# Hybrid decoder layer on one core: the weights of two modulation groups loaded ahead of the last chunk of x, and their products between the transposes

## The chip, the cores and the metric

One core of a Trainium2 chip runs the whole program. The metric is the device time of one execution in microseconds; the median over the runs of a kernel is compared. A profile shows one execution on that core, with the five engines apart: PE (TensorE), ACT (ScalarE), DVE (VectorE), POOL (GpSimd) and SP (SyncE), which here only issues transfers.

## The reference

One layer of a decoder trunk for 1024 prompt tokens and 8 x 8 sample tokens, D_MODEL = 1024, in float32. What matters here is its opening:

```python
mod = (silu(c) @ w_ada + b_ada)[:, None, :]          # w_ada: (1024, 6144)
sh1, sc1, gt1, sh2, sc2, gt2 = split(mod, 6)
h = rmsnorm(x, g_mix) * (1 + sc1) + sh1              # x: (tokens, 1024)
z = h @ w_in                                         # then mixers, output projection, FFN
```

`c` has nine rows, one for the prompt and eight for the samples, so `mod` is a small product with a large weight. No row of `z` can be complete before every token's norm is known and `sc1` and `sh1` are there for the input rows that are multiplied.

## The kernel before

All engines run programs of their own, written out by hand, and wait on semaphores. The order within an engine is the order of the code. Activations are kept transposed (model dimension on partitions), 1088 tokens in three chunks of 384, 384 and 320 columns. Each float32 weight block is split into a high half (`w_hi`, ScalarE) and a low half (`w_lo`, VectorE), and each product is three TensorE passes (high x high, low x high, high x low), `one_pass`, line 1867.

The opening goes so. **SP** (lines 443 to 456) loads x in chunks in the order `X_CH` = 2, 0, 1, then the weights of two modulation groups (`ada_load(0)` and `ada_load(1)`, line 432, 1 MB each), then the first two blocks of `w_in` (`load`), then four more groups into the place of x tokens that are no longer needed (`ada_load_x`, line 440; it waits until TensorE has transposed that chunk and ScalarE has squared it). **TensorE** transposes x, two model tiles at a time: `turn_x(t)`, t = 0 to 11, four of them for each chunk, line 1924. **VectorE** copies each of them from PSUM to `xT` (`take_x`, line 1312). **ScalarE** squares each of nine token tiles with a sum along the row (line 945, tile index j = 0 to 8 in the order of `X_TT`), takes the root for a chunk (`col_rms`, line 920), VectorE inverts it and puts it on a diagonal (`first_rstd`, lines 1300 and 1303), TensorE spreads it over the partitions by a product with ones (`spread`, line 1946), and ScalarE copies that out (`take_rstd`, line 930).

A modulation group (256 of the 6144 columns) takes two products on TensorE: `group_product` (line 1956; eight matmuls, result copied by ScalarE's `group_rows`, line 891) and `group_turn` (line 1973; result plus bias by ScalarE's `group_mod`, line 898). Groups 0 and 1 give the scale and the shift for the first two tiles of `h`. When all norms and these are known, ScalarE splits the first weight block (`split_hi(0)`, line 857), VectorE forms the rows of `h` (`first_rows`, lines 1319 to 1342) and TensorE begins the gate block (line 2016) together with the first input block (line 1867). Groups 2 to 9 are spread between those.

Of the kernel before, what the change touches and what calls it, by code (L numbers as in the profile page):

```python
# [63 lines left out]
T_SS, T_GATE, T_L1, T_L2, T_YP, T_BP, T_BM, T_OUT, T_OUTB, T_FFN = 12, 13, 14, 42, 66, 70, 78, 86, 94, 102  # L64
T_Y = T_FFN + 6 * FT
R_CT, R_VEC, R_ADA = 0, 1, 2
# [4 lines left out]
X_CH = (2, 0, 1)  # L71
# [19 lines left out]
def ada_rounds(a):  # L91

    r = R_ADA + 2 * a
    return r, r + 1
# [17 lines left out]
def trunk(nc, x_prompt, x_sample, c_prompt, c_sample, state_pool, state_c, state_n, state_m,  # L112
# [11 lines left out]
    with top:  # L124
# [152 lines left out]
        def pair(name):  # L277
            return [sem(name + "0"), sem(name + "1")]
# [12 lines left out]
        round_full, round_free = pair("round_full"), pair("round_free")  # L291
# [41 lines left out]
        def turn(k, i=0, per=0):  # L333
            assert per % 2 == 0
            return k % 2, k // 2 + i * (per // 2)

        def wait_full(eng, sems, k, i=0, per=0, inc=1):

            slot, n = turn(k, i, per)
            eng.wait_ge(sems[slot], n * inc + inc)  # L340

        def wait_free(eng, sems, k, i=0, per=0):

            slot, n = turn(k, i, per)
            if per or n:
                eng.wait_ge(sems[slot], n)
# [69 lines left out]
        def _(sp):  # L416
            def w_cols(w, col, n=P):
                return w[:, ds(col, n)].rearrange("(k p) n -> p k n", p=P)

            def load(n, src, i=0, per=0, kt=KT):  # L420

                wait_free(sp, raw_free, n, i, per)
                sp.dma_start(raw[:, n % 2, :].rearrange("p (k n) -> p k n", k=kt), src).then_inc(raw_in[n % 2], 16)

            def ada_src(g, i=0, per=0):
                return w_cols(w_ada[0], i * (256 * per) + 256 * g, 256)

            def ada_load(a, i=0, per=0):

                ring = a if a < ADA_X.start else a - len(ADA_X)  # L430
                wait_free(sp, ada_free, ring, i, per)
                sp.dma_start(ada_w[:, ring % 2, :, :], ada_src(ADA_ORDER[a] if a < ADA0 // 2 else a, i, per)
                             ).then_inc(ada_in[ring % 2], 16)
# [9 lines left out]
            for c in X_CH:  # L443
                n = 3 * c + (3 if c < 2 else 2)
                sp.dma_start(xtok[:, 3 * c:n, :], xp[:, 3 * c:n, :]).then_inc(x_in[c], 16)
                if c == 2:
                    sp.dma_start(xtok[0:SMP, 8, :], x_sample.rearrange("b t d -> (b t) d")).then_inc(xs_in, 16)
            ada_load(0)
            ada_load(1)
            load(0, w_cols(w_in[0], GATE_COL))  # L450
            load(1, w_cols(w_in[0], 0))
            for a in ADA_X:
# [394 lines left out]
        def _(act):  # L847
# [38 lines left out]
            def ada_rows_out(r, a, i=0, per=0):  # L886

                wait_full(act, round_full, r, i, per)
                if a not in ADA_X:
                    act.sem_inc(ada_free[a % 2], 1)  # L890
                act.activation(ada_rows[:, :], bank(r, 256), ACT.Copy).then_inc(round_free[r % 2], 1)
# [17 lines left out]
            def group_rows(a):  # L909
                ada_rows_out(ada_rounds(a)[0], a)  # L910

            def group_mod(a):
                mod_out(ada_rounds(a)[1], 2 * ADA_ORDER[a])
# [12 lines left out]
            def take_rstd(pos):  # L926

                t0, t1 = CH[X_CH[pos]]
                act.wait_ge(spread_full, pos + 1)
                act.activation(rstdb[:, t0:t1], dense[:, 3 * (pos % 2) + 2, 0:t1 - t0], ACT.Copy).then_inc(rstdb_ready, 1)  # L930
                if pos == 2:
                    act.wait_ge(rstdb_ready, 3)
                    act.sem_inc(tile_free[T_SS % 2], 1)
# [3 lines left out]
            for j, tt in enumerate(X_TT):  # L937
                rows = P if tt < 8 else SMP
                if j % 3 == 0:
                    act.wait_ge(x_in[X_CH[j // 3]], 16)  # L940
                if tt == 8:
                    act.wait_ge(xs_in, 16)
                if j >= 2:
                    act.wait_ge(ssum_ready, j)
                act.activation(xjunk[0:rows, j % 2, :], xtok[0:rows, tt, :], ACT.Square,
                               accum_out=ssum[0:rows, tt:tt + 1]).then_inc(ssum_ready, 1)
                if j % 3 == 2:
                    col_rms(j // 3)
                if j in (4, 7):
                    take_rstd(j // 3 - 1)  # L950
            wait_full(act, round_free, R_VEC)
            group_rows(0)
            group_mod(0)
            group_rows(1)
            take_rstd(2)
            group_mod(1)
            split_hi(0)
            group_rows(2)
            group_mod(2)
# [900 lines left out]
        def _(pe):  # L1860
# [19 lines left out]
            def free_tile(k, i=0, per=0):  # L1880
                wait_free(pe, tile_free, k, i, per)
# [31 lines left out]
            def turn_x(t):  # L1913

                c, k = X_CH[t // 4], 2 * (t % 4)
                if t % 4 == 0:
                    pe.wait_ge(x_in[c], 16)
                    if c == 2:
                        pe.wait_ge(xs_in, 16)
                free_tile(t)  # L1920
                for a in range(2):
                    for j in range(3):
                        rows = P if 3 * c + j < 8 else SMP
                        ins = pe.transpose(dense[:, 3 * (t % 2) + a, P * j:P * j + rows],  # L1924
                                           xtok[0:rows, 3 * c + j, P * (k + a):P * (k + a) + P], ident[0:rows, 0:rows])
                ins.then_inc(tile_full[t % 2], 1)
# [12 lines left out]
            def spread(pos):  # L1939

                t0, t1 = CH[X_CH[pos]]
                pe.wait_ge(diag_ready, pos + 1)
                if pos == 2:
                    free_tile(T_SS)
                    pe.wait_ge(rstdb_ready, 1)
                ins = pe.matmul(dense[:, 3 * (pos % 2) + 2, 0:t1 - t0], ones[:, :], diag[:, t0:t1], start=True, stop=True)
                ins.then_inc(spread_full, 1)
                if pos == 2:
                    pe.wait_ge(spread_full, 3)
                    pe.sem_inc(tile_full[T_SS % 2], 1)  # L1950
# [26 lines left out]
            def group_product(a):  # L1977

                r = ada_rounds(a)[0]
                if a in ADA_X:  # L1980
                    pe.wait_ge(adax_in[a - ADA_X.start], 16)
                    take(r)
                    ada_matmuls(r, ada_x(a))
                else:
                    ada_product(r, a if a < ADA_X.start else a - len(ADA_X))

            def group_turn(a):
                ada_turn(ada_rounds(a)[1])
# [1 line left out]
            for t in range(4, 6):  # L1990
                turn_x(t)
            spread(0)
            for t in range(6, 10):
                turn_x(t)
            spread(1)
            turn_x(10)
            wait_full(pe, round_free, R_VEC)
            wait_full(pe, round_free, R_CT)
            pe.wait_ge(cT_ready, 1)
            group_product(0)  # L2000
            turn_x(11)
            group_turn(0)
            group_product(1)
            spread(2)
            group_turn(1)
            group_product(2)
            group_turn(2)
            group_product(3)
# [378 lines left out]
```

## Time and profile before

| what | value |
|---|---|
| median of three runs | 1986.21 us |
| the runs | 1984.85 to 1988.93 us |
| the profiled execution | 1987.68 us |
| its span, first to last instruction | 1985.5 us |
| its mean granted TensorE clock | 0.983 |
| TensorE busy | 1912.7 us, 96% |
| VectorE, ScalarE, GpSimd busy | 35%, 23%, 5% |

Busy time is the time in which an engine has an instruction under way. The granted clock is given as a share of full speed. The change lies in the first 40 us of the span, about its first fiftieth.

### The profile page before, as it was taken

To read this page: it belongs to the slowest core of one execution; us is meant where nothing else is said; L and a number is where in the kernel's file an instruction comes from. 1 tells how busy PE (TensorE), PEld (TensorE's weight loads), DVE (VectorE), ACT (ScalarE), POOL (GpSimd) and SP (SyncE) were. 2 spreads that over 40 slices of the span, in tenths; PEclk is the share of its full clock that TensorE was granted. 3 is DMA by queue.
4 is the path that set the end of the run, shared out by engine and by line. 5 is a ranking of instruction groups with operands and counts; after the bars stand their busy time and mean duration, and the time that the engine had idled before them with its cause. 6 is when DMAs were issued, how large, how long until landed. Compare 5 with 4: busy or idle time off the path is not lost.

```text
span 1985.5 us, 28627 instructions
## 1 busy us (share of the span) xinstructions
PE 1912.7 (96%) x11797; PEld 1847.4 (93%) x11797; DVE 698.3 (35%) x1240; ACT 450.1 (23%) x708; POOL 103.6 (5%) x217
## 2 busy tenths in 40 slices
PE   7999999999999999887899999999999999999997
PEld 5899999999999999766799999999999999999997
DVE  5311110013333333343735482343343244244236
ACT  5321211123333333412202122111111111111113
POOL 0010047010000000021000000000000000000000
PEclk9999999999999999988899999999999999999999
DMA  9653345342333333587743401111111111111102
GB/s 338 224 166 127 122 138 158 120 140 70 103 102 102 102 102 102 152 223 248 254 147 101 142 12 64 43 43 42 42 42 53 42 42 42 42 42 50 45 32 90
DMA packets 219344, 211.12 MB, mean 106 GB/s; under 512 B 13499, under 2 KB 187439, under 8 KB 219279
## 3 DMA queue, kind: packets, MB, share of 16 engines
q1 hardware_dynamic: 210093, 176.29, 29.1%
q10 hardware_dynamic: 7786, 29.57, 3.7%
q0 software_dynamic: 1408, 4.46, 0.7%
q8 instruction: 41, 0.67, 0.1%
q14 instruction: 16, 0.13, 0.0%
HBM read 156.00 MB, written 54.41 MB: 106 GB/s over the span
## 4 chain that ended last, share of the span: by engine, by line
PE 90%; DMA 4%; DVE 3%; ACT 1%; SPq 1%; issue 1%; ACTq 0%; DVEq 0%
PE dense L1867 79%; PE misc L2116 1%; PE misc L2120 1%; DMA z_scratch<-stage 1%; PE dense L2293 1%; PE misc L1956 1%; PE misc L2089 1%; DMA out_dram<-cst 1%; PE misc L2118 1%; PE dense L1924 1%; DMA out_dram<-cs 1%; SPq L587 1%; PE misc L2227 0%; PE dense L2016 0%; PE misc L2097 0%
## 5 line engine op out<-in xcount | busy, mean ns | idle before, releaser
L1867 PE MATMUL dense<-act_hi,w_hi 128*128 128x384 f32 (+1 forms) x2616 | 615.8, 342 | 11.8 <-DVE act_lo L1288 6.8
L1867 PE MATMUL dense<-act_hi,w_lo 128*128 128x384 f32 (+1 forms) x2616 | 583.1, 329 | 0.0
L1867 PE MATMUL dense<-act_lo,w_hi 128*128 128x384 f32 (+1 forms) x2616 | 583.0, 329 | 0.0
L1867 PEld LDWEIGHTS dense<-act_hi,w_hi 128*128 128x128 f32 x2616 | 451.8, 189 | 28.8 <-issue 15.6
L1867 PEld LDWEIGHTS dense<-act_hi,w_lo 128*128 128x128 f32 x2616 | 450.0, 189 | 3.0 <-issue 3.0
L1867 PEld LDWEIGHTS dense<-act_lo,w_hi 128*128 128x128 f32 x2616 | 448.9, 189 | 1.3 <-issue 1.3
L1273 DVE TENSOR_TENSOR w_lo<-raw,w_hi 128x1024 fp32r<-128x1024 f32 x131 | 160.9, 1229 | 508.7 <-ACT w_hi L857 508.6
L857 ACT ACTIVATE w_hi<-raw 128x1024 fp32r<-128x1024 f32 x132 | 139.8, 1059 | 298.3 <-PE dense L1867 287.4
L1867 PE MATMUL dense<-a_hi,w_lo 128*128 128x384 f32 (+1 forms) x480 | 106.3, 329 | 0.0
L1803 DVE SCALAR_TENSOR_TENSOR hmT<-dense,mod,hmT 128x768 f32<-128x768 f32 x80 | 81.4, 1017 | 69.3 <-PE dense L1867 68.8
L1867 PE MATMUL dense<-a_lo,w_hi 128*128 128x384 f32 (+1 forms) x480 | 105.7, 328 | 0.0
L1002 ACT ACTIVATE stage<-dense 128x768 f32<-128x768 f32 x52 | 42.1, 810 | 279.0 <-PE dense L1867 278.8
L1867 PE MATMUL dense<-a_hi,w_hi 128*128 128x384 f32 (+1 forms) x480 | 105.0, 327 | 0.0
L1787 DVE TENSOR_TENSOR a<-dense,sil 128x768 f32<-128x768 f32 x22 | 21.1, 957 | 186.0 <-PE dense L1867 186.0
L1867 PEld LDWEIGHTS dense<-a_hi,w_lo 128*128 128x128 f32 x480 | 81.8, 188 | 0.0
L1867 PEld LDWEIGHTS dense<-a_lo,w_hi 128*128 128x128 f32 x480 | 81.7, 190 | 0.0
L1867 PEld LDWEIGHTS dense<-a_hi,w_hi 128*128 128x128 f32 x480 | 81.6, 188 | 0.0
L1217 ACT ACTIVATE a_hi<-a 128x1088 fp32r<-128x1088 f32 x22 | 24.5, 1113 | 250.5 <-DVE a L1788 250.5
L1090 ACT ACTIVATE hs<-misc,cur 128x257 f32<-128x257 f32 x32 | 15.2, 476 | 196.4 <-PE misc L2116 196.4
L851 ACT ACTIVATE sil<-dense 128x768 f32<-128x768 f32 x22 | 17.9, 813 | 179.6 <-PE dense L1867 179.6
L1481 DVE SCALAR_TENSOR_TENSOR cst<-cst,cur,misc 128x257 f32<-128x257 f32 x64 | 30.8, 482 | 78.1 <-PE misc L2120 78.1
L1867 PE MATMUL dense<-act_hi,wres_hi 128*128 128x384 f32 (+1 forms) x168 | 47.9, 339 | 3.8 <-DVE act_lo L1288 3.4
(316 smaller groups left out, 1519.5 us busy)
## 6 DMA issues: line engine op xcount, KB each, us to landing
z_scratch<-stage ACTq DMA_DIRECT2D x52, 544.0 KB, 2.7
raw<-in_w_in_dram SPq DMA_DIRECT2D x53, 512.0 KB, 3.6
raw<-in_w_gate_up_dram SPq DMA_DIRECT2D x44, 512.0 KB, 3.6
ada_w<-in_w_ada_dram SPq DMA_DIRECT2D x20, 1024.0 KB, 7.0
stage<-z_scratch SPq DMA_DIRECT2D x24, 544.0 KB, 3.8
raw<-in_w_down_dram SPq DMA_DIRECT2D x22, 512.0 KB, 3.5
oin<-z_scratch SPq DMA_DIRECT2D x16, 544.0 KB, 4.4
qkv<-z_scratch SPq DMA_DIRECT2D x8, 1024.0 KB, 6.0
```

The costliest lines, as they stand in the source:

```text
L587: sp.dma_start(cs[s][:, b, :, :], state_c[0, b, h].rearrange("(p a) e -> p a e", a=2)).then_inc(states_in[s], 16)
L857: act.activation(w_of(n)[0], raw[:, n % 2, :], ACT.Copy).then_inc(hi_ready, 1)
L1002: act.activation(wide(stage[:, k % 2, :]), tile_wide(k), func)
L1217: act.activation(a_hi[:, f, :], a32[:, f, :], ACT.Copy).then_inc(ahi_ready, 1)
L1273: dve.tensor_tensor(lo, raw[:, n % 2, :], hi.bitcast(F32), ALU.subtract).then_inc(raw_free[n % 2], 1)
L1481: dve.scalar_tensor_tensor(out=cst[:, h, a, :], in0=cst[:, h, a, :], scalar=cur[:, c, 4, h:h + 1], in1=bank(r, E1), op0=ALU.mult, op1=ALU. ...
L1787: dve.tensor_tensor(wide(a32[:, f, :]), tile_wide(t), wide(sil[:, :]), ALU.mult)
L1803: dve.scalar_tensor_tensor(out=wide(x1), in0=tile_wide(t), scalar=gt[:, 0:1], in1=wide(x1), op0=ALU.mult, op1=ALU.add)
L1867: ins = pe.matmul(tile(k, c), w[:, off:off + P], x[:, xr, t0:t1], start=(first and p == 0), stop=(last and p == 2))
L1924: ins = pe.transpose(dense[:, 3 * (t % 2) + a, P * j:P * j + rows], xtok[0:rows, 3 * c + j, P * (k + a):P * (k + a) + P], ident[0:rows, 0: ...
L1956: ins = pe.matmul(misc[CR * j:CR * j + CR, r % 2, 0:256], cT[:, kk, :], w[:, kk, :], start=(kk < 4), stop=(kk >= 4))
L2089: ins = pe.transpose(bank(r)[:, P * a:P * a + P], src[:, a, :], ident[:, :])
```

## The change

SP loads the weights of groups 0 and 1 between the second chunk of x that it loads (chunk 0) and the third (chunk 1). TensorE does the products of both groups around the last four transposes, and ScalarE does its copies for both groups ahead of the squares of the third chunk.

```diff
                 if c == 2:
                     sp.dma_start(xtok[0:SMP, 8, :], x_sample.rearrange("b t d -> (b t) d")).then_inc(xs_in, 16)
-            ada_load(0)
-            ada_load(1)
+                if c == X_CH[1]:
+                    ada_load(0)
+                    ada_load(1)
...
                 if j % 3 == 2:
                     col_rms(j // 3)
-                if j in (4, 7):
-                    take_rstd(j // 3 - 1)
-            wait_full(act, round_free, R_VEC)
-            group_rows(0)
-            group_mod(0)
-            group_rows(1)
+                if j == 4:
+                    take_rstd(0)
+                if j == 5:
+                    wait_full(act, round_free, R_VEC)
+                    group_rows(0)
+                    take_rstd(1)
+                    group_mod(0)
+                    group_rows(1)
+                    group_mod(1)
             take_rstd(2)
-            group_mod(1)
             split_hi(0)
...
             spread(0)
-            for t in range(6, 10):
+            for t in range(6, 8):
                 turn_x(t)
-            spread(1)
-            turn_x(10)
             wait_full(pe, round_free, R_VEC)
             wait_full(pe, round_free, R_CT)
             pe.wait_ge(cT_ready, 1)
             group_product(0)
-            turn_x(11)
+            spread(1)
             group_turn(0)
             group_product(1)
+            turn_x(8)
+            group_turn(1)
+            for t in range(9, T_SS):
+                turn_x(t)
             spread(2)
-            group_turn(1)
             group_product(2)
```

The order on TensorE, between the eighth transpose and the products of group 2. The rows with `ident,xtok` are transposes (six for a `turn_x`), `ada_w,cT` is a `group_product` of groups 0 and 1, `sel,ada_rows` a `group_turn`, `diag,ones` a `spread`, `xtok,cT` the product of group 2. Before, where the six transposes ahead of the first row are those of `turn_x(9)`:

```order
L1946 MATMUL dense<-diag,ones 128x384
L1924 MATMUL dense<-ident,xtok 128x128 x6
L1956 MATMUL misc<-ada_w,cT 32x256 x8
L1924 MATMUL dense<-ident,xtok 128x128 x6
L1973 MATMUL misc<-sel,ada_rows 128x9 x2
L1956 MATMUL misc<-ada_w,cT 32x256 x8
L1946 MATMUL dense<-diag,ones 128x384
L1973 MATMUL misc<-sel,ada_rows 128x9 x2
L1956 MATMUL misc<-xtok,cT 32x256 x8
```

And with the change, where `turn_x(7)` is ahead of the first row:

```order
L1959 MATMUL misc<-ada_w,cT 32x256 x8
L1949 MATMUL dense<-diag,ones 128x384
L1976 MATMUL misc<-sel,ada_rows 128x9 x2
L1959 MATMUL misc<-ada_w,cT 32x256 x8
L1927 MATMUL dense<-ident,xtok 128x128 x6
L1976 MATMUL misc<-sel,ada_rows 128x9 x2
L1927 MATMUL dense<-ident,xtok 128x128 x18
L1949 MATMUL dense<-diag,ones 128x384
L1959 MATMUL misc<-xtok,cT 32x256 x8
```

Both groups now stand ahead of the last `spread`, and the third chunk's four `turn_x` stand behind the product of group 1. The lines have moved by three.

The order on ScalarE, from the roots of the second loaded chunk (`rcol`) to the first weight split (`w_hi`). The squares are the rows with `xtok`, `rstdb` is a `take_rstd`, `ada_rows` a `group_rows`, `mod` a `group_mod`. Before:

```order
L920 ACTIVATE rcol<-ssum,epsc 128x3
L945 ACTIVATE act_lo,ssum<-xtok 128x1024 x2
L930 ACTIVATE rstdb<-dense 128x384
L945 ACTIVATE act_lo,ssum<-xtok 128x1024
L920 ACTIVATE rcol<-ssum,epsc 128x3
L891 ACTIVATE ada_rows<-misc 128x256
L898 ACTIVATE mod<-misc,vec 128x9 x2
L891 ACTIVATE ada_rows<-misc 128x256
L930 ACTIVATE rstdb<-dense 128x384
L898 ACTIVATE mod<-misc,vec 128x9 x2
L857 ACTIVATE w_hi<-raw 128x1024
```

And with the change:

```order
L921 ACTIVATE rcol<-ssum,epsc 128x3
L892 ACTIVATE ada_rows<-misc 128x256
L931 ACTIVATE rstdb<-dense 128x384
L899 ACTIVATE mod<-misc,vec 128x9 x2
L892 ACTIVATE ada_rows<-misc 128x256
L899 ACTIVATE mod<-misc,vec 128x9 x2
L946 ACTIVATE act_lo,ssum<-xtok 128x1024 x3
L921 ACTIVATE rcol<-ssum,epsc 128x3
L931 ACTIVATE rstdb<-dense 128x384
L858 ACTIVATE w_hi<-raw 128x1024
```

The three squares of the third chunk now stand behind the copies of both groups, and only the last `take_rstd` is left between their root and the split. VectorE's order is the same in both.

## Rows read from the trace of the kernel before

**Rows 1.** The page: busy us, share of the span and instructions of each engine.
```profile
PE 1912.7 (96%) x11797; PEld 1847.4 (93%) x11797; DVE 698.3 (35%) x1240; ACT 450.1 (23%) x708; POOL 103.6 (5%) x217
```
**Rows 2.** The chain of waits, 0 to 110 us: start us, us, what.
```profile
38.64 1.15 DVE w_lo L1273
```
**Rows 3.** ScalarE's timeline, 21 to 34 us: start us, us, instruction [idle before <-releaser].
```profile
21.66 0.30 ACT L920 ACTIVATE rcol<-ssum,epsc 128x3 f32<-128x3 f32 x1
...
24.99 0.49 ACT L930 ACTIVATE rstdb<-dense 128x384 f32<-128x384 f32 x1 [0.96 <-PE dense L1946]
25.38 1.05 ACT L945 ACTIVATE act_lo<-xtok 128x1024 fp32r<-128x1024 f32 x1
...
26.55 0.30 ACT L920 ACTIVATE rcol<-ssum,epsc 128x3 f32<-128x3 f32 x1
...
28.75 0.43 ACT L898 ACTIVATE mod<-misc,vec 128x9 f32<-128x9 f32 x2 [0.72 <-PE misc L1973]
29.87 0.38 ACT L891 ACTIVATE ada_rows<-misc 128x256 f32<-128x256 f32 x1 [0.69 <-PE misc L1956]
31.11 0.49 ACT L930 ACTIVATE rstdb<-dense 128x384 f32<-128x384 f32 x1 [0.86 <-PE dense L1946]
32.00 0.43 ACT L898 ACTIVATE mod<-misc,vec 128x9 f32<-128x9 f32 x2 [0.40 <-PE misc L1973]
32.31 1.05 ACT L857 ACTIVATE w_hi<-raw 128x1024 fp32r<-128x1024 f32 x1
```
**Rows 4.** TensorE's timeline, 0 to 100 us, with the same columns.
```profile
19.91 2.08 PE L1924 MATMUL dense<-ident,xtok 128*128 128x128 f32 x12
...
24.04 0.91 PE L1946 MATMUL dense<-diag,ones 128*128 128x384 f32 x2
...
26.44 1.07 PE L1956 MATMUL misc<-ada_w,cT 128*32 128x256 f32 x16
...
28.15 0.57 PE L1973 MATMUL misc<-sel,ada_rows 128*128 128x9 f32 x4
28.64 1.07 PE L1956 MATMUL misc<-ada_w,cT 128*32 128x256 f32 x16
30.16 0.91 PE L1946 MATMUL dense<-diag,ones 128*128 128x384 f32 x2 [0.44 <-DVE diag L1303]
...
37.33 0.73 PE L2016 MATMUL dense<-act_hi,w_hi 128*128 128x384 f32 x3 [2.01 <-ACT act_hi L884]
39.83 1.27 PE L1867 MATMUL dense<-act_hi,w_hi 128*128 128x384 f32 x3 [1.77 <-DVE w_lo L1273]
...
44.61 1.25 PE L1956 MATMUL misc<-xtok,cT 128*32 128x256 f32 x16
...
75.40 1.66 PE L1956 MATMUL misc<-ada_w,cT 128*32 128x256 f32 x16 [2.06 <-DMA ada_w<-in_w_ada_dram]
```
**Rows 5.** VectorE's timeline: the inverse for the third chunk of x.
```profile
29.22 0.17 DVE L1300 RECIPROCAL rcol<-rcol 128x3 f32<-128x3 f32 x1
```
**Rows 6.** SP's issues and, with KB, us to landing: chunk 1, group 1, group 5.
```profile
2.59 0.76 SPq L445 DMA_DIRECT2D xtok<-in_x_prompt_dram  x1
xtok<-in_x_prompt_dram SPq DMA_DIRECT2D x1, 1536.0 KB, 12.9
3.94 8.21 SPq L432 DMA_DIRECT2D ada_w<-in_w_ada_dram  x1
ada_w<-in_w_ada_dram SPq DMA_DIRECT2D x1, 1024.0 KB, 17.5
28.80 0.53 SPq L440 DMA_DIRECT2D xtok<-in_w_ada_dram  x1
xtok<-in_w_ada_dram SPq DMA_DIRECT2D x1, 1024.0 KB, 9.0
```
**Rows 7.** Busy us by stretch: PE, PEld, DVE, ACT, POOL, then TensorE's granted clock.
```profile
35.00:40.00 5.00, 1.22 (x12) 0.64 (x5) 4.55 (x8) 3.37 (x6) 0.00 (x0) 0.82 1.09 348
40.00:45.00 5.00, 5.00 (x20) 4.42 (x24) 4.17 (x7) 0.43 (x2) 0.00 (x0) 0.50 1.14 311
```

## The prediction

> **What bounds the kernel now.** I read the page first. TensorE is busy for 96% of the span [rows 1], so outside the opening nearly all of the time is its own work, which the change neither adds to nor takes from: the same matmuls are issued in another order. What the change can win or lose is the moment at which TensorE's unbroken work begins. The chain of waits of the first 110 us says which moment that is: TensorE's first three-pass block waits for VectorE's low half of the weights, which runs at 38.64 us [rows 2], and TensorE starts on it at 39.83 [rows 4]. From there TensorE is the chain, almost alone.
>
> I then went backwards along ScalarE's timeline. That low half and the first rows of h both stand behind ScalarE's split of the first weight block, at 32.31 [rows 3]. Behind the split every step hangs on the one before it, in an order that the change leaves alone: copy of group 2, its turn, second split, copy of group 3, high halves of h. So I take the start of that split as the place to measure: what it moves by, the end moves by. Just ahead of the split stand the copy of the third chunk's norms (31.11) and the modulation of group 1 (32.00, after 0.40 of waiting for TensorE) [rows 3]. So one thing could be won: without group 1 in between, the split can follow the copy of the norms in 0.39, as the square at 25.38 follows the copy at 24.99 [rows 3], and not in 1.20.
>
> Last I asked what sets the copy of the norms: the spread on TensorE at 30.16, which waits for VectorE's diagonal [rows 4], which follows the inverse at 29.22 [rows 5]. The roots were started at 26.55 [rows 3], long before that. VectorE came to the inverse only when it had copied the last transpose. Before the change, then, the transposes hold the norms, and the squares have 2.4 us to spare (29.22 less 26.55 and the root's 0.30).
>
> **The change, part by part.** *The moved loads.* Chunk 1 lands at 2.59 + 12.9 = 15.5, group 1 at 3.94 + 17.5 = 21.4 [rows 6]. Exchanged, with the same bytes ahead of what follows, chunk 1 lands at about 21.4 and the weights of the groups before 17.5. The weights were not waited for: TensorE comes to group 0 when its program lets it. I cost the earlier weights at nothing, and the later chunk too, since its first transpose stands at 26.4 below and its first square at 28.0. That cover is 5 us; without it each microsecond of lateness would count in full.
>
> *Group 0.* Transposes 6 and 7 end at 19.91 + 2.08 = 22.0, and the product follows (1.07 long [rows 4]). ScalarE has finished the roots of chunk 0 at 21.66 + 0.30 [rows 3], so it copies the product at once, at 23.2.
>
> *Second spread.* VectorE's work ahead of it is unchanged, so it stays at 24.04 and ScalarE's copy of it at 24.99 [rows 3, 4].
>
> *Turn of group 0, group 1.* TensorE turns at 24.04 + 0.91 = 24.95. The product of group 1 starts 0.49 after the turn (28.64 less 28.15 [rows 4]), at 25.4. From a product over a six-transpose tile to the next turn it is 28.15 less 26.44 = 1.71 [rows 4]: tile 8 stands at 26.4 and the turn of group 1 at 27.1. The copy that this turn needs starts 1.23 after the product (29.87 less 28.64) and takes 0.38 [rows 3, 4], to 27.0, so it is just in time. The modulation starts 0.60 after the turn (28.75 less 28.15), at 27.7.
>
> *Squares of the third chunk.* They now begin behind that modulation, 0.31 later (32.31 less 32.00 [rows 3]), at 28.0; before, even the last of them started at 25.38. Three at 1.05 put the last at 30.1. The root starts 1.17 after the last square (26.55 less 25.38) and takes 0.30 [rows 3], to 31.6. Meanwhile tile 9 starts 0.49 after the turn, at 27.6. At 1.04 a tile (half of 2.08) tile 11 stands at 29.7. In the old order it started 1.07 after 26.44, at 27.5, and the inverse came 1.7 later; so the transposes would allow it at 31.4. The squares now come last, by 0.2, and without them the shift would be little smaller.
>
> *The new chain.* Inverse at 31.6; spread 0.94 later (30.16 less 29.22 [rows 4, 5]), 32.5; copy of the norms 0.95 later (31.11 less 30.16 [rows 3, 4]), 33.5; split 0.39 later, **33.9** against 32.31. The sum: the spread moves from 30.16 to 32.5, which loses 2.4; the step from the spread to the split shrinks from 2.15 to 1.34, which wins 0.8. Net **+1.6 us**.
>
> What is late next: SP may overwrite chunk 1 with the weights of groups 4 and 5 only after its squares, so the later of those two loads starts near 31.8 and not at 28.80. It landed at 28.80 + 9.0 = 37.8 [rows 6], and would land near 40.8. The first product that reads them stands at 44.61 [rows 4], or 46.2 with the shift. What queues behind these loads on SP (groups 6 and 7, small tables, further weights) moves by the same 3 us, and is used later still. I cost this at nothing.
>
> The joints that I carried over are rows of the same pairs of instructions, except from the root to the inverse (no row shows it free of other waits): 0 to 0.3, and I take 0, since the next steps start at once elsewhere. With the rounding, the shift lies between +1.2 and +2.0 where the clock behaves as before.
>
> **TensorE's clock.** At 35 to 40 the granted clock falls to a mean of 0.82, and at 40 to 45 it is 0.50, that is 1.2 GHz [rows 7]. Ahead of the slow blocks TensorE idled for 2.01 and then 1.77 [rows 4]. Those gaps stay, since they lie behind the split. But a new gap arises: the transposes end near 30.7 (29.7 + 1.04) and the spread starts at 32.5, 1.8 us idle where 0.44 was [rows 4]. The Trainium skill says in "TensorE: Matmul & The Clock Gate" (section on why this matters for your kernels) that idle gaps between matmul bursts send the array back to half rate. By that rule the half rate could begin at this gap; the row at 37.33 shows a gap of 2.01 whose next matmuls still took 0.73, at the full rate, so I leave the clock as it is in the forecast and keep the rule as a rival.
>
> **The rivals.** *A, slower: the clock falls at the new gap.* Then what stands between 32.5 and the split's followers runs at half rate. A group's product takes 1.66 at the half rate against 1.07 (75.40 against 28.64 [rows 4]), twice +0.59; the spread, 0.91, and the turn, 0.57, at most double. If all of it is on the path, 2.7 us, and with the shift +4.3: 1990.5. If half is hidden beside ScalarE's split, +2.9: 1989.1. It decides if the clock has fallen before 33. For it: the gap, and thin work after it. Against it: the longer gap ahead of 37.33, which cost its next matmuls nothing.
>
> *B, the half-rate stretch shrinks.* TensorE was busy all of 40 to 45 at 0.50 [rows 7]; at the full rate that work takes 2.5 less. With the shift that is -0.9: 1985.3. Nothing in the gaps behind the split speaks for it but that the clock's moment is not tied to the program.
>
> *C, the change does nothing.* The shift at the split is swallowed on the way, as the new transposes' end and the old chain lie within a few us: 1986.2. Against it: VectorE and ScalarE wait for one another from the split on, with no slack that I found.
>
> **How the numbers follow.** The profiled execution took 1987.68, so the sum against it gives 1989.3. It lies 1.47 above the median of the runs; against the median, 1986.21 + 1.6 = **1987.8 us**. Forecast 0.68, A 0.14, B 0.11, C 0.07. The low end is B, 1985.3; the high end is A's full price, 1990.5; no more than 2 in 10 is outside, most of it the runs' own spread. About 0.2%, 4.0 us, is what a measurement here can tell from no change. Only A in full goes past it: slower 0.08. No case gains so much: faster 0.03. The same: 0.89.
>
> **What would show it.** Right: the group products at about 22 and 25.4; the three squares of chunk 1 at 28 to 31 behind both modulations; the last spread at about 32.5 after an idle TensorE; the split near 33.9; the first three-pass block near 41.4, with everything behind it shifted alike. Wrong at the loads: a transpose or square that waits for chunk 1. Wrong at the squares: a spread before 31.5. Rival A: a granted clock of 0.5 before 35. Rival B: a mean clock above 0.7 in the 5 us after the first block. The whole prediction is wrong if the split comes earlier than 32.3, or if a later stage waits for a load that was pushed back.

## The result, and the profile after

| kernel | median, us | runs | lowest to highest |
|---|---|---|---|
| before | 1986.05 | 20 | 1982.23 to 1990.2 |
| changed | 1990.46 | 20 | 1985.58 to 1993.97 |

The ratio is 1.0017 with a 95% interval of 1.001 to 1.0024, that is 2.0 to 4.8 us slower and 3.4 in the middle. The forecast was 1.6 slower, in a range up to 1990.5. The sign and the place were right; the size was about half of what came. The median lies 0.04 us below the top of the range, so that it lies inside is luck as much as a matter of the sum.

The changed kernel's opening, on TensorE (start us, us, instruction, and in brackets the idle time before it with what ended it):

```profile
20.10 1.47 PE L1927 MATMUL dense<-ident,xtok 128*128 128x128 f32 x12
21.50 1.07 PE L1959 MATMUL misc<-ada_w,cT 128*32 128x256 f32 x16
23.63 0.91 PE L1949 MATMUL dense<-diag,ones 128*128 128x384 f32 x2 [1.05 <-DVE diag L1306]
...
24.82 1.07 PE L1959 MATMUL misc<-ada_w,cT 128*32 128x256 f32 x16
25.82 0.87 PE L1927 MATMUL dense<-ident,xtok 128*128 128x128 f32 x6
...
28.86 0.88 PE L1927 MATMUL dense<-ident,xtok 128*128 128x128 f32 x6 [0.18 <-DVE xT L1315]
31.98 0.91 PE L1949 MATMUL dense<-diag,ones 128*128 128x384 f32 x2 [2.24 <-DVE diag L1306]
33.20 1.56 PE L1959 MATMUL misc<-xtok,cT 128*32 128x256 f32 x16 [0.30 <-PE dense L1949]
...
36.21 1.94 PE L1959 MATMUL misc<-xtok,cT 128*32 128x256 f32 x16
39.92 1.25 PE L2020 MATMUL dense<-act_hi,w_hi 128*128 128x384 f32 x3 [1.77 <-ACT act_hi L885]
42.42 1.27 PE L1870 MATMUL dense<-act_hi,w_hi 128*128 128x384 f32 x3 [1.25 <-DVE w_lo L1276]
...
94.83 0.51 PE L1976 MATMUL misc<-sel,ada_rows 128*128 128x9 f32 x4
```

The groups' products stand at 21.5 and 24.8 and the last spread at 31.98, after 2.24 us of idling. Before, that spread stood at 30.16 with 0.44 of idling [rows 4]. The first three-pass block starts at 42.42, against 39.83 [rows 4], which is 2.59 later. The last row is a turn between the first two units of the dense stage, called "the turn" below; I use it as the point at which the opening is over. Before, it stood here:

```profile
92.48 0.51 PE L1973 MATMUL misc<-sel,ada_rows 128*128 128x9 f32 x4
```

The two differ by 94.83 - 92.48 = 2.35 us, inside the measured interval. But the two executions were not level when they came to the change. VectorE's inverse for chunk 0, the second that is loaded, waits for nothing that the change moved, and it stood at 23.11 before and at 22.69 with the change:

```profile
23.11 0.17 DVE L1300 RECIPROCAL rcol<-rcol 128x3 f32<-128x3 f32 x1
...
22.69 0.17 DVE L1303 RECIPROCAL rcol<-rcol 128x3 f32<-128x3 f32 x1
```

The transposes just ahead of it took 2.08 us in the first execution [rows 4] and 1.47 in the second (20.10 above). So the profiled execution of the changed kernel came to the change 0.42 us early. Counted from this inverse, the first block comes 3.01 later and the turn 2.77, and 2.77 is what the opening costs. ScalarE's timeline of the changed kernel shows the squares where they were expected:

```profile
27.14 0.43 ACT L899 ACTIVATE mod<-misc,vec 128x9 f32<-128x9 f32 x2 [0.72 <-PE misc L1976]
27.46 1.05 ACT L946 ACTIVATE act_lo<-xtok 128x1024 fp32r<-128x1024 f32 x1
...
30.71 0.30 ACT L921 ACTIVATE rcol<-ssum,epsc 128x3 f32<-128x3 f32 x1
32.93 0.49 ACT L931 ACTIVATE rstdb<-dense 128x384 f32<-128x384 f32 x1 [1.93 <-PE dense L1949]
33.55 1.06 ACT L858 ACTIVATE w_hi<-raw 128x1024 fp32r<-128x1024 f32 x1
```

They begin right behind the modulation of group 1, and the split starts at 33.55, against 32.31 [rows 3]: 1.24 later, or 1.66 counted from the inverse. VectorE shows what the last inverse waited for:

```profile
26.80 3.94 DVE L1315 COPY xT<-dense 128x768 f32<-128x768 f32 x4 [2.63 <-PE dense L1927]
31.04 0.18 DVE L1303 RECIPROCAL rcol<-rcol 128x3 f32<-128x3 f32 x1 [0.31 <-ACT rcol L921]
```

The copies of the transposes end 0.31 before the inverse, which waits for ScalarE's root. It stood at 29.22 before [rows 5]. And TensorE's granted clock (the third number from the right) over the same stretch, the first row for one microsecond alone:

```profile
33.00:34.00 1.00, 0.80 (x12) 0.59 (x16) 0.00 (x0) 0.87 (x2) 0.00 (x0) 0.82 1.07 379
...
30.00:35.00 5.00, 2.48 (x18) 0.89 (x18) 1.95 (x7) 2.71 (x6) 0.00 (x0) 0.86 0.63 205
35.00:40.00 5.00, 2.94 (x21) 1.63 (x21) 3.17 (x5) 3.35 (x8) 0.00 (x0) 0.50 1.09 348
40.00:45.00 5.00, 3.75 (x13) 3.29 (x14) 4.96 (x7) 1.38 (x4) 0.00 (x0) 0.50 1.09 336
45.00:50.00 5.00, 5.00 (x36) 4.02 (x35) 1.83 (x5) 1.64 (x4) 0.00 (x0) 0.77 1.14 353
```

It falls between 33 and 34, in the thin work behind the new gap, where it fell between 35 and 40 before [rows 7]. The products of groups 2 and 3 take 1.56 and 1.94, where 1.07 is a product's time at the full rate [rows 4]. That is the part that the forecast left out. The split is 1.24 late and the first block 2.59 (1.66 and 3.01 from the inverse): the difference, 1.35, arises between the two.

Chunk 1 landed as computed (SP's issue of chunk 1, and its KB and us to landing):

```profile
3.83 8.11 SPq L445 DMA_DIRECT2D xtok<-in_x_prompt_dram  x1
xtok<-in_x_prompt_dram SPq DMA_DIRECT2D x1, 1536.0 KB, 17.8
```

3.83 + 17.8 = 21.6, against 15.5 before; 21.4 was expected. Its first transpose stands at 25.82 and its first square at 27.46, so nothing waited for it, and the group products above have no DMA wait ahead of them.

The profiled execution's whole span grew by more than the opening, 1991.2 against 1985.5. The span of a single execution does not resolve 2 us: a version below whose opening is over 2 us shorter than before has a profiled span that is 3.6 longer. So the experiments are read at two places, the opening's events in the trace and the ratio of many runs.

### The profile page after: what moved, and what is told of

Its sections match the earlier page's. It is cut to its first block, busy times and chain, and to the rows that moved or that the text cites. A ratio compares the mean times of both kernels' runs of the same rounds, so it can differ in the third digit from the quotient of the medians.

```text
span 1991.2 us, 28627 instructions
## 1 busy us (share of the span) xinstructions
PE 1915.6 (96%) x11797; PEld 1848.9 (93%) x11797; DVE 698.8 (35%) x1240; ACT 450.3 (23%) x708; POOL 103.5 (5%) x217
## 4 chain that ended last, share of the span: by engine, by line
PE 89%; DMA 4%; DVE 3%; ACT 2%; SPq 1%; issue 1%; ACTq 0%; DVEq 0%
PE dense L1870 79%; PE misc L2120 1%; PE misc L2124 1%; PE misc L1959 1%; PE dense L2297 1%; DMA z_scratch<-stage 1%; PE misc L2093 1%; DMA out_dram<-cst 1%; DMA oin<-z_scratch 1%; PE misc L2122 1%; PE dense L1927 1%; DMA out_dram<-cs 1%; SPq L588 1%; PE misc L2231 0%; PE dense L2020 0%
```

## The experiments

The theory after the result: the moved loads do nothing. The new order on TensorE and ScalarE delays the last spread, because transposes and squares of chunk 1 now queue behind groups 0 and 1. And the idle gap that this leaves takes TensorE's clock to the half rate early. Rivals were the later chunk, the squares alone, and a chain behind the split that is longer for some other reason.

All times in the table are starts in us; the turn is the one at 92.48 before. The inverse is VectorE's for chunk 0, which stands ahead of every edit. It varies by 1.5 us from one execution to the next, so shifts are counted from it below wherever it matters.

| kernel | inverse | last spread | first block | turn | ratio to before, 95% interval |
|---|---|---|---|---|---|
| before | 23.11 | 30.16 | 39.83 | 92.48 | |
| changed | 22.69 | 31.98 | 42.42 | 94.83 | 1.0017 [1.001, 1.0024] |
| loads alone | 23.09 | 30.14 | 39.81 | 91.89 | 0.9994 [0.9981, 1.0007] |
| order alone | 22.96 | 32.25 | 42.85 | 95.06 | 1.002 [1.0011, 1.0029] |
| changed, gap filled | 22.71 | 32.01 | 41.09 | 94.68 | 1.0011 [1.0, 1.0021] |
| order, squares early | 23.00 | 32.50 | 43.06 | 95.32 | 1.0015 [1.0006, 1.0025] |
| before, gaps filled | 23.59 | 30.65 | 40.32 | 90.22 | 0.9995 [0.9986, 1.0005] |
| splits early | 23.54 | 30.59 | 36.06 | 89.26 | 0.9981 [0.9971, 0.9991] |
| group 0 alone | 22.47 | 28.58 | 38.57 | 90.90 | 0.9996 [0.9988, 1.0005] |
| group 0 and splits | 23.13 | 29.25 | 34.71 | 88.86 | 0.9981 [0.9971, 0.999] |
| changed, splits early | 22.08 | 31.37 | 38.88 | 89.85 | 0.9997 [0.9988, 1.0005] |

### The loads alone

```diff
             for c in X_CH:
...
-            ada_load(0)
-            ada_load(1)
+                if c == X_CH[1]:
+                    ada_load(0)
+                    ada_load(1)
```

Expected: 

> Only SP's part of the change: the weights of groups 0 and 1 ahead of chunk 1, with TensorE and ScalarE in the order of before. Theory (the loads matter nothing, the order of the work does): chunk 1 lands near 21.4 us, just as its first square (21.86) and first transpose (22.47) want it, so the first weight split starts within 0.3 us of 32.31, the first three-pass block within 0.5 of 39.83, and the time is within 0.1% of before. Rival (the later chunk is what costs): a transpose or a square waits for the chunk, and the split starts 1 us or more later, as in the changed kernel (33.55).

TensorE's timeline of this kernel:

```profile
22.45 1.65 PE L1925 MATMUL dense<-ident,xtok 128*128 128x128 f32 x12 [0.48 <-DVE xT L1313]
...
39.81 1.27 PE L1868 MATMUL dense<-act_hi,w_hi 128*128 128x384 f32 x3 [1.29 <-DVE w_lo L1274]
```

The first transposes of chunk 1 start at 22.45 and wait for VectorE, not for the chunk. The block starts where it did. The later chunk is ruled out as a cost, and the earlier weights as a gain. The turn, though, came 0.59 earlier (91.89): TensorE's granted clock was at 0.73 between 35 and 40 and at 0.58 between 40 and 45, where it was at 0.82 and 0.50 before [rows 7], so it fell and rose again about 0.8 us earlier. Spread and block had moved by no more than 0.02. So the moment of the clock differs from one execution to the next, and a difference of some tenths at the turn of two single traces shows nothing.

### The order alone

The changed kernel's TensorE and ScalarE programs, with SP's two lines put back behind the loop:

```diff
-                if c == X_CH[1]:
-                    ada_load(0)
-                    ada_load(1)
+            ada_load(0)
+            ada_load(1)
             load(0, w_cols(w_in[0], GATE_COL))
```

Expected: 

> The changed order on TensorE and ScalarE, with SP's loads as before. Theory: as the changed kernel: split at 33.5, first three-pass block near 42.4 if the clock falls in the idle time ahead of the last spread and near 41.1 if it does not; time 0.1 to 0.25% over before. Rival (the order needs the weights early and fails without them): group 1, which lands at 21.4 here, or group 0 at 18.5, is waited for, and the split starts later than 34.

```profile
32.25 0.91 PE L1948 MATMUL dense<-diag,ones 128*128 128x384 f32 x2 [2.25 <-DVE diag L1305]
...
42.85 1.27 PE L1869 MATMUL dense<-act_hi,w_hi 128*128 128x384 f32 x3 [1.25 <-DVE w_lo L1275]
```

TensorE's rows show the same gap (2.25) and the same late block: 1.66 at the split (33.82) and 3.17 at the block from the inverse, where the changed kernel has 1.66 and 3.01. The ratio, 1.002, is that of the changed kernel within their intervals. The whole cost is in the order of the work.

### The gap filled

```diff
                 turn_x(t)
+            pe.wait_ge(rstdb_ready, 1)
+            for _ in range(12):
+                pe.transpose(dense[:, 2, 0:P], ident[:, :], ident[:, :])
             spread(2)
```

Expected: 

> The changed kernel with 12 transposes of the identity into a free bank (1.7 us at the full rate) in TensorE's idle time ahead of the last spread; nobody reads them. Theory (1.3 of the 2.6 us at the first three-pass block come from the half rate that begins in that gap): the granted clock stays at 1.0 until 37, the split still starts near 33.5, the turn of group 2 and the copies behind it come 0.7 to 1.4 earlier, and the first three-pass block starts near 41.1 and not 42.4. Rival (the clock costs nothing there, the chain behind the split is only longer): the block still starts at 42.4.

TensorE's timeline, with the twelve idle transposes in the first row:

```profile
29.59 1.47 PE L2011 MATMUL dense<-ident 128*128 128x128 f32 x12
32.01 0.91 PE L1949 MATMUL dense<-diag,ones 128*128 128x384 f32 x2 [0.94 <-DVE diag L1306]
33.22 1.07 PE L1959 MATMUL misc<-xtok,cT 128*32 128x256 f32 x16 [0.30 <-PE dense L1949]
...
41.09 1.27 PE L1870 MATMUL dense<-act_hi,w_hi 128*128 128x384 f32 x3 [1.77 <-DVE w_lo L1276]
...
45.87 1.79 PE L1959 MATMUL misc<-xtok,cT 128*32 128x256 f32 x16
```

and its granted clock:

```profile
35.00:40.00 5.00, 2.32 (x23) 1.38 (x23) 4.52 (x8) 4.01 (x8) 0.00 (x0) 1.00 1.09 349
40.00:45.00 5.00, 3.91 (x14) 3.91 (x15) 4.93 (x8) 0.43 (x2) 0.00 (x0) 0.56 1.10 332
45.00:50.00 5.00, 5.00 (x36) 3.49 (x35) 1.16 (x2) 2.26 (x6) 0.00 (x0) 0.76 1.14 330
```

The product of group 2 is back at 1.07 and the block at 41.09, 1.33 earlier and 1.26 behind the kernel before, just the shift of the split. Counted from the inverse, split and block are now both 1.66 late. So the half rate's share of the first block, 1.35, is shown, and a chain behind the split that is longer for another reason is out. In this trace most of it is not kept: at the turn this kernel is 0.15 ahead of the changed one (94.68 against 94.83). The half rate began later here, but it ended no sooner (0.76 of the full rate between 45 and 50, against 0.77), so more of the dense blocks ran in it, and later in the opening, between 75 and 80, it was at 0.50 where the changed kernel had 0.80.

Whether the runs keep more than this trace is open: the ratios, 1.0011 and 1.0017, do not tell the two apart. The clock's part is borne out over the runs, though: each run has a mean granted clock for its whole execution, and the average of these is 0.9817 for the changed kernel (20 runs), 0.9815 for the order alone and 0.9818 with the squares early (11 each), against 0.9827 with the gap filled (11) and 0.9829 for the kernel before (33).

### The squares early

```diff
-                if j == 5:
+                if j == 6:
                     wait_full(act, round_free, R_VEC)
                     group_rows(0)
+                if j == 7:
                     take_rstd(1)
                     group_mod(0)
-                    group_rows(1)
-                    group_mod(1)
+            group_rows(1)
+            group_mod(1)
```

with SP's loads as before. Expected: 

> The changed order on TensorE, the loads as before, and ScalarE's three squares of chunk 1 put between its copies for groups 0 and 1 again (the root comes ahead of the copy of group 1). Theory (transposes and squares are nearly level in the changed order): the root is ready by 27, the inverse now waits for VectorE's last copy of a transpose, and comes only 0.2 to 0.5 earlier than 31.04; the split stays at 33.0 to 33.5. Rival (the squares alone are the loss): the inverse comes back to 29.2 and the split to 31.5.

VectorE's timeline of this kernel:

```profile
28.76 2.88 DVE L1315 COPY xT<-dense 128x768 f32<-128x768 f32 x3 [0.70 <-PE dense L1927]
31.56 0.17 DVE L1303 RECIPROCAL rcol<-rcol 128x3 f32<-128x3 f32 x1
```

The root stood at 26.77, four microseconds earlier, and the inverse still came at 31.56, directly behind the last copy of a transpose. My number was a miss: I expected 0.2 to 0.5 sooner than 31.04, and it is later (by 0.21, counted from the first inverse), since the last square now stands ahead of the copy of group 1 and holds up TensorE's turn and the transposes behind it. The rival, that the squares alone are the loss, is out by over 2 us. Undoing the order of the squares alone wins nothing. Undoing that of the transposes alone was not run; in the changed kernel the root stands at 30.71, and the inverse can't come before it.

### The price of the half rate by itself

The kernel before, with the same idle transposes in the two gaps that it has behind the split (12 ahead of the gate block, 11 ahead of the first three-pass block).

```diff
+            free_tile(T_GATE)
+            for _ in range(12):
+                pe.transpose(dense[:, 3, 0:P], ident[:, :], ident[:, :])
             halves(0)
-            free_tile(T_GATE)
...
+                        free_tile(T_L1)
+                        for _ in range(11):
+                            pe.transpose(dense[:, 2, 0:P], ident[:, :], ident[:, :])
                         halves(1)
-                        free_tile(T_L1)
```

Expected: 

> The kernel before, with transposes of the identity into free banks in TensorE's two idle stretches behind the split (12 ahead of the gate block, 11 ahead of the first three-pass block); nobody reads them. Measures the price of the half rate by itself. Theory: the granted clock stays at 1.0 through 35 to 45, the work from the first three-pass block on is 2.0 to 2.5 us shorter, and the time falls by 0.1% or a little more. Rival (VectorE and ScalarE pace that stretch, not TensorE's clock): the clock is up but the end of the stretch (the next gate block at 45.8) moves by less than 1 us.

```profile
40.32 0.77 PE L1867 MATMUL dense<-act_hi,w_hi 128*128 128x384 f32 x3 [0.56 <-DVE w_lo L1273]
...
43.96 0.77 PE L2018 MATMUL dense<-act_hi,w_hi 128*128 128x384 f32 x3
```

TensorE's rows: the second gate block starts 3.64 us after the first three-pass block, where it took 5.96 before (39.83 to 45.79 there), and the granted clock is 1.00 throughout 30 to 50. From the first three-pass block to the turn it takes 49.90 us, 2.75 less than before (2.0 to 2.5 was expected); the execution came to the edit 0.48 late, so that 2.26 is left of it in the table. The expected gain in time is not confirmed: the ratio, 0.9995, does not resolve it; its interval reaches from 2.8 us faster to 1 us slower. And this is the version whose profiled span is longer in spite of its opening.

### The splits early

The two weight splits on ScalarE go into its waits beside the squares, the low half on VectorE ahead of the first rows of h, and the high halves ahead of the modulations of groups 2 and 3.

```diff
+                if j == 7:
+                    split_hi(0)
                 if j in (4, 7):
                     take_rstd(j // 3 - 1)
+            split_hi(1)
...
             take_rstd(2)
             group_mod(1)
-            split_hi(0)
             group_rows(2)
+            h_high(0)
             group_mod(2)
-            split_hi(1)
             group_rows(3)
-            h_high(0)
             h_high(1)
...
-                    if p == 0 and j == 0:
-                        split_lo(1)
...
+            split_lo(1)
             dve.wait_ge(rstdb_ready, 3)
```

Expected: 

> The kernel before, with both first weight splits moved on ScalarE from behind the copy of the last norms into its idle time beside the squares, the low half on VectorE ahead of the first rows of h, and the high halves of h ahead of the modulations of groups 2 and 3. Theory (after the norms the opening is one chain over ScalarE and VectorE, and what stands in it counts in full): the first rows of h start near 31.8 and not 33.8, the first three-pass block near 36 and not 39.8, and the time falls by 0.15 to 0.3%. Rival (products of groups 2 and 3, or their loads, hold the first block): it starts after 38.5.

```profile
35.46 0.76 PE L2016 MATMUL dense<-act_hi,w_hi 128*128 128x384 f32 x3
36.06 0.66 PE L1867 MATMUL dense<-act_hi,w_hi 128*128 128x384 f32 x3
```

TensorE starts the gate block and the first block in one go, without the gaps, and at the full rate. Counted from the inverse, the block is 4.2 us earlier and the turn 3.65, and the ratio is 0.9981, 3.8 us faster: this version beats both kernels. What was moved is work that stood in the chain behind the norms and did not depend on them. TensorE also runs at the full rate from 35 to 45 here (1.00, where it had 0.82 and 0.50 before), and how much of the turn's gain is that was not separated.

### Group 0 alone

```diff
-            for t in range(6, 10):
+            for t in range(6, 8):
                 turn_x(t)
-            spread(1)
-            turn_x(10)
             wait_full(pe, round_free, R_VEC)
             wait_full(pe, round_free, R_CT)
             pe.wait_ge(cT_ready, 1)
             group_product(0)
-            turn_x(11)
+            for t in range(8, 10):
+                turn_x(t)
+            spread(1)
+            for t in range(10, T_SS):
+                turn_x(t)
             group_turn(0)
```

with ScalarE's copy of group 0 behind the first square of chunk 1. Expected: 

> The kernel before with one step of the change alone: the product of group 0 goes ahead of transpose 8 (its copy behind the first square of chunk 1 on ScalarE), and all four transposes of chunk 1 stay ahead of the turn of group 0 and of group 1. Theory (what costs in the change is that the turn of group 0 and group 1 stand ahead of the transposes of chunk 1; group 0 alone fills idle time and takes 1.07 us out of the way of the last transpose): the inverse for chunk 1 comes 0.5 to 1.0 earlier than in the kernel before, the split and the first three-pass block likewise, time 0 to 0.1% less. Rival (any product ahead of these transposes delays them by its own length): the inverse comes 0.5 to 1 later.

VectorE's timeline:

```profile
22.47 0.17 DVE L1301 RECIPROCAL rcol<-rcol 128x3 f32<-128x3 f32 x1
...
23.98 3.75 DVE L1313 COPY xT<-dense 128x768 f32<-128x768 f32 x4
27.65 0.17 DVE L1301 RECIPROCAL rcol<-rcol 128x3 f32<-128x3 f32 x1
```

The four copies run without a break, and the inverse for chunk 1 comes at 27.65, 5.18 behind that for chunk 0, where it was 6.11 before: 0.93 earlier, inside what was expected. (Of the 1.57 between 27.65 and 29.22, 0.64 was there already at the first inverse.) So a group's product ahead of these transposes does no harm where TensorE idles anyway; the rest of the new order did it: the second spread, the turn of group 0, and the product and turn of group 1 ahead of the transposes, and the squares behind the copies. These were not all tried apart. The turn of the dense stage comes 0.94 earlier, counted in the same way. The ratio, 0.9996, agrees in sign and does not resolve it.

This version has no new gap ahead of the last spread (0.50), and still its clock fell near 33, ahead of the idle time behind the split; the longest idle time just before was 0.78 (TensorE's rows, and the granted clock):

```profile
32.16 0.58 PE L1974 MATMUL misc<-sel,ada_rows 128*128 128x9 f32 x4 [0.78 <-issue]
32.68 1.64 PE L1957 MATMUL misc<-xtok,cT 128*32 128x256 f32 x16
...
30.00:35.00 5.00, 3.53 (x40) 1.73 (x39) 3.11 (x6) 3.68 (x10) 0.00 (x0) 0.80 1.09 348
```

So the gap is not the only way to an early fall: in the four versions with the gap of 1.84 to 2.25 the clock fell between 32 and 35, and in this one it did without it.

### Both gains, and the changed kernel with early splits

The first combines the last two versions: group 0 alone with the moves of the early splits, on ScalarE at these places.

```diff
                 if j == 6:
                     wait_full(act, round_free, R_VEC)
                     group_rows(0)
+                if j == 7:
+                    split_hi(0)
                 if j in (4, 7):
                     take_rstd(j // 3 - 1)
-            wait_full(act, round_free, R_VEC)
-            group_rows(0)
+            split_hi(1)
             group_mod(0)
```

Expected: 

> The step of group 0 alone, together with the weight splits and high halves moved as in the version that starts the first three-pass block at 36.1. Theory: the two gains add, the block starts near 35.2, the granted clock stays at 1.0 until 65, and the time is 0.2 to 0.3% under before. Rival (products of groups 2 and 3 now hold it): no earlier than 36.

Its block starts at 34.71, 0.94 earlier than with the splits alone when counted from the inverse, so the gains add there. By the turn nothing of that is left (0.01), and the ratio is the same, 0.9981. TensorE's rows show what takes it, here and, in the last row, in the version with the splits alone:

```profile
62.92 1.07 PE L1957 MATMUL misc<-ada_w,cT 128*32 128x256 f32 x16 [1.59 <-DMA ada_w<-in_w_ada_dram]
...
74.62 1.27 PE L1868 MATMUL dense<-act_hi,w_hi 128*128 128x384 f32 x3 [3.13 <-DVE w_lo L1275]
...
63.38 1.07 PE L1956 MATMUL misc<-ada_w,cT 128*32 128x256 f32 x16 [0.70 <-DMA ada_w<-in_w_ada_dram]
```

The opening now outruns the weights of group 8 and waits 1.59 for them, where the splits alone waited 0.70: the gain of 0.94 goes into this wait. The wait for the next low half is 3.13, twice that of the kernel before (1.56 there), but the splits alone have it too (3.40). The part of the expectation on the time, 0.2 to 0.3%, was just missed.

The second puts the splits early in the changed kernel, at these places, with the other moves as above.

```diff
                     group_rows(0)
+                    split_hi(0)
                     take_rstd(1)
...
                     group_mod(1)
+            split_hi(1)
             take_rstd(2)
```

Expected: 

> The changed kernel with the weight splits and high halves moved in the same way (the splits stand in ScalarE's waits for the second and the last spread). Theory (the shift of the last spread goes through to the end whatever follows it): the first three-pass block starts 1.1 to 1.6 us later than 36.1, that is 37.2 to 37.7, when the clock stays up, and up to 2 us later still when it falls in the gap ahead of the last spread; time 0.05 to 0.15% over the version with the splits alone. Rival (with the chain behind it shorter, the shift is swallowed): 36.5 or less.

TensorE's rows:

```profile
31.37 0.91 PE L1948 MATMUL dense<-diag,ones 128*128 128x384 f32 x2 [2.25 <-DVE diag L1306]
32.59 1.91 PE L1958 MATMUL misc<-xtok,cT 128*32 128x256 f32 x16 [0.30 <-PE dense L1948]
...
38.88 0.95 PE L1869 MATMUL dense<-act_hi,w_hi 128*128 128x384 f32 x3
```

The gap and the slow product are there again, and the block comes 2.82 later than with the splits alone, or 4.28 counted from the inverse: 2.24 at the spread and 2.04 behind it, where the clock is at the half rate. The first is more than the 1.1 to 1.6 that was expected, since the split behind the spread, which won back 0.58 in the changed kernel, does not stand there any more. At the turn 2.05 of it is left. The ratio is 0.9997 against 0.9981, 0.16%, where 0.05 to 0.15% was expected. So the changed order costs about the same on another chain behind it, though the two intervals just overlap.

## Why the prediction was right, and where it was short

**What bounds the kernel, and the place to measure:** right. TensorE's dense work is untouched, and with the gap filled the split's shift, 1.66, is the first block's shift too. So "what it moves by, the end moves by" held where the clock stayed at the full rate, and not in the changed kernel, where it fell.

**The moved loads at nothing:** right, chunk 1 at 21.6 for 21.4, and shown by the loads alone, which left spread and block within 0.02 us. The loads that were pushed back cost nothing either: the later of those of groups 4 and 5 was issued at 31.21 and landed after 7.8, at 39.0 (40.8 expected), and is read from 47.20 on.

**The step times up to the split:** right in order and nearly in size. The squares came last by 0.31 (0.2 was expected), the inverse stood at 31.04 (31.6), the spread at 31.98 (32.5), the split at 33.55 (33.9). The shift of the split was 1.24 for 1.6 in the trace, and 1.66 counted from the inverse, since the second spread did not stay at 24.04 but came at 23.63. That it fits so well is partly luck: the spread lost 2.24 for 2.4, and the step from the spread to the split won 0.58 for 0.8, since the split followed the copy of the norms in 0.62 and not in 0.39. Joints taken from rows of the same pairs were thus good to some tenths over ten steps.

**"So I leave the clock as it is in the forecast":** this step failed. The clock fell between 33 and 34, behind the gap of 2.24, and the products of groups 2 and 3 took 1.56 and 1.94 for 1.07; this put 1.35 us between the split and the first block, which the sum had at nothing, and so the block stood at 42.42 and not near 41.4. It was rival A, to which I gave 0.14. I had dismissed it by one row, the block at 37.33 that ran at full rate after 2.01 of idling. That row tells only what came right behind the gap; in the same trace the clock fell a microsecond later. The Trainium skill's rule on idle gaps ("TensorE: Matmul & The Clock Gate", why this matters for your kernels) pointed the right way, and the trace agrees: the granted clock was 0.86 between 30 and 35 in the changed kernel, with the new gap, and 1.00 in the kernel before. Group 0 alone, where the clock fell without such a gap, is not covered by it.

**Rival A's price:** near the lower of its two figures at the first block (3.01 from the inverse, where half the price gave +2.9), and decided as stated, except that it fell near 33.6 and not before 33. At the end of the opening 1.1 of it is left. One term was too small: 1.66 was read as a product at the half rate, and the clock fell only within it; a product wholly at the half rate took 1.94.

**B, that the half-rate stretch shrinks:** out. The granted clock was 0.50 from 40 to 45 and 0.77 from 45 to 50, and the stretch was longer than before. Its ground, that the clock's moment is not tied to the program, holds: it moved the turn of the loads alone by 0.59.

**C, that the shift is swallowed:** out. The interval of the changed kernel, from 1.001, lies above no change, and so does that of the order alone, from 1.0011.

**The sum:** 1.66 from the split and 1.1 from the clock are the 2.77 of the opening; the measured 3.4 has an interval from 2.0 to 4.8 that holds it. Whether the remaining 0.6 us is noise or a later effect was not settled.

## What to carry to other kernels

Before moving work into a wait, look at what the waiting engine does next. Here one product filled idle time and brought the norms 0.9 us forward in the trace, while the rest of what was put ahead of the last transposes delayed these, and everything else hung on them. Put the work that depends on nothing (here weight splits) into the waits, and keep the chain that ends last free of it. Cost a gap on TensorE by the work that runs behind it, not by its own length alone: here the half rate lasted from about 33.6 to 47.3 us. And before two traces are compared at an event, see whether they were level at an event ahead of the change: here they were apart by up to 1.5 us.

## What the runs showed of the hardware that was not expected

The clock's return need not follow the resumed work at once. With the gap filled, TensorE's first three-pass block came 1.33 us earlier (41.09 against 42.42), and the clock came back no sooner: 0.76 and 0.77 between 45 and 50. So what a fill wins at one block need not be kept; in these two traces 1.33 shrank to 0.15. Where the fill kept the clock at 1.00 from 30 to 50, in the kernel before, the stretch from the first block to the turn did get 2.75 us shorter. In both cases transposes of the identity that nobody reads, about 0.12 us each (1.47 for twelve), went with the full rate over gaps of 2 us. And the fall needs no long gap: with group 0 alone the clock fell near 33 behind idle times of at most 0.78 us, in work that the kernel before did at 1.00.
